# Short sets between long ones, projections dealt out by VectorE's time, and one copy for the values of a pair of heads

## The chip, the cores and the metric

The kernel runs on the 8 cores of one Trainium2 chip, each with the same program on its own half of one batch entry's query blocks. The metric is the device time of the slowest core in microseconds (us). TensorE (PE in the profile) multiplies matrices into PSUM, VectorE (DVE), ScalarE (ACT) and GpSimd (POOL) do the rest, and SyncE (SP) issues most of the transfers.

## The reference

One decoder block with two attention branches over the same 4096 tokens and 16 meta tokens:

```python
u = rmsnorm(h, pre_norm_g)
proj = u @ w_in
(cq, ckv, k_pe_raw, z_mla, fq, fk, fv, f_logit, z_fox, gate_a, gate_b) = split(proj)
q  = rmsnorm(cq)  @ w_uq          # MLA: 16 heads, 64 + 32 rotary
kv = rmsnorm(ckv) @ w_ukv         # MLA: keys 64, values 64
o_mla = causal_block_attention(q_m, k_m, v_mla, MLA_SCALE)
y_mla = (o_mla * silu(z_mla)) @ w_br_mla
cum = cumsum(log_sigmoid(f_logit + fox_forget_b))
o_fox = causal_block_attention(fq, fk, fv, FOX_SCALE, cum)   # 16 heads of 64
y_fox = (o_fox * silu(z_fox)) @ w_br_fox
mixed = (sigmoid(gate_a) * y_mla + sigmoid(gate_b) * y_fox) @ w_out
h = h + rmsnorm(mixed, post_norm_g)
```

## The kernel before

A core has 33 blocks of 128 keys (9 + 8 + 8 + 8 in key classes 0 to 3) and 16 own blocks of queries, in four sets of 512 queries, M = 0 to 3. The program has four stages: a preamble (norms, latent projections, rotary rows, and the projections of classes 0 to 2 for MLA pair 0), the attention, the branch products (`tensor_branches`), and the output.

**Attention.** It goes through 16 units: for each of 8 pairs of heads one MLA unit, then one FoX unit (`UNITS`). A unit goes through eight sets (`SETS`), each of them one M and one head. A set is cut into groups by `score_groups(M)`: 3, 7, 11 and 15 groups for M = 0, 1, 2, 3, so a unit has 72. A group is 1024 columns of scores on PE (L615), one exponential of 128x1024 on ACT (L790, `exp_done`) and 1024 columns of values on PE (L632), which come `LAG` = 3 groups after the scores. The scores have two buffers in PSUM (`ST`), so the scores of group n wait for the exponential of n - 2. The first and the third of the last three groups of each set hold diagonal blocks, which POOL masks (L1204) ahead of the values.

**End of a set.** With the last values of a set, VectorE runs `vector_norm`: transpose (L961), reciprocal (L963), transpose (L965) and product (L969), each waiting for the one before. Then POOL multiplies by the gate (L1238) into `OGS[M % 2]`, and after head 1 SP saves it. POOL runs these products and the masks in the order of the plan. The values' accumulator `OP` has two buffers, taken in turn by the sets.

**Projections in between.** `attention_plan` writes out one list that every engine follows. Between the groups it places the projections for later units, in parts of single matmuls. They leave PE into two PSUM buffers (`PJ`, taken in turn), and are copied out by VectorE (`vector_proj`; the helper `vector_copy` gives all copies line L823): keys and queries in two copies of 64x512, one per head, the values in two copies of 128x256, a gate z by ScalarE's tanh (L732) and one product (L914). VectorE follows the plan's order too, so a copy behind a `vector_norm` waits for it. A unit places this (columns on PE in brackets):

- MLA unit: FoX keys and values of classes 0 to 2, then FoX q and z of classes 0 to 2 (75,776). The first unit also has MLA class 3 and, after it, 17 steps of the cumulative sums ("cum": L642 to L648 on PE, `vector_cum` on VectorE).
- FoX unit: FoX class 3, `("weights", pair + 1)`, then MLA k, v, q, z of the next pair, class by class (57,600). An MLA k of 512 tokens is one matmul of 512 columns, a v four matmuls of 128, a q two times two of 512, a z eight of 512. A FoX k, q or z is eight of 512, a FoX v 32 of 128.
- The last FoX unit has class 3, `("weights", 8)` and the first 8 of the 64 branch products (`EARLY_BRANCH`, L588 and L590, 16 matmuls of 512; both `PJ` buffers are held until tanh L779 and product L984 are done).

**The planner's costs.** A projection costs its columns plus `COPY_COLS` = 2048 for each PSUM buffer that it fills. The total of a unit is dealt out evenly over its first 69 groups (`work`): after group `done` so much is placed that the sum reaches `total * done / work`. A part that overdraws the budget leaves less for the next group.

Of the kernel before, what the change touches and what calls it, by code (L numbers as in the profile page):

```python
# [75 lines left out]
    K_TOK[_c] = [(128 * _b, 512), (128 * _b + 512, 512)]  # L76
    V_BLK[_c] = [(_b, 4), (_b + 4, 4)]
CUM_STEPS = 17
COPY_COLS = 2048
LAG = 3  # L80
EARLY_BRANCH = 8
UNITS = [(mla, pair) for pair in range(8) for mla in (True, False)]
SETS = [(1, 0), (0, 0), (1, 1), (0, 1), (2, 0), (2, 1), (3, 0), (3, 1)]
RUNS = [(4 * r, min(4, NB - 4 * r)) for r in range(9)]
TURNS = NB + 6
kps_turn = {b0 + n + 4: r for r, (b0, n) in enumerate(RUNS)}
# [45 lines left out]
def attention_plan():  # L132

    plan = []
# [28 lines left out]
    def columns(items):  # L163
        out = 0
        for it in items:
            if it[0] == "cum":
                out += 512 + COPY_COLS
            elif it[0] not in ("weights", "latent_weights"):
                n, cols = matmuls(Proj(*it, None, None))
                out += n * cols + COPY_COLS * (2 if it[0] == "q" and it[1] else 1)  # L170
        return out

    def place(items, budget):
        while items and budget > 0:
            it = items[0]
            if not isinstance(it, Part):
                if it[0] in ("weights", "latent_weights"):
                    plan.append(items.pop(0))
                    continue
                if it[0] == "cum":  # L180
                    u = None
                    if it[1] >= 2:
                        u = (count["u"], count["b"] % 2)
                        count["u"] += 1
                        count["b"] += 1
                    plan.append(("cum", (it[1], u)))
                    items.pop(0)
                    budget -= 512 + COPY_COLS
                    continue
                p = proj(*it)  # L190
                items[0] = Part(p, 0, matmuls(p)[0])
            p, first, end = items[0]
            cols = matmuls(p)[1]
            each = matmuls(p)[0] // len(p.uses)
            k = min(end, first + -(-budget // cols), first - first % each + each)
            plan.append(("part", Part(p, first, k)))
            budget -= (k - first) * cols + (COPY_COLS if k % each == 0 else 0)
            items[0] = Part(p, k, end)
            if k == end:
                items.pop(0)  # L200
                plan.append(("proj", p))
        return budget

    def filler(at):
        mla, pair = UNITS[at]
        items = []
        if mla:
            if at == 0:
                items += of_class(True, 0, 3, "kvqz") + [("latent_weights", 1)]
                items += [("cum", k) for k in range(CUM_STEPS)]  # L210
            for c in range(3):
                items += of_class(False, pair, c, "kv")
            for c in range(3):
                items += of_class(False, pair, c, "qz")
        else:
            items += of_class(False, pair, 3, "kvqz")
            if pair < 7:
                items.append(("weights", pair + 1))
                for c in range(4):
                    items += of_class(True, pair + 1, c, "kvqz")  # L220
                if pair < 6:
                    items.append(("latent_weights", pair + 2))
            else:
                items += [("weights", 8)]
                items += [("branch", True, k // 4, k % 4, k) for k in range(EARLY_BRANCH)]
        return items

    late = []
    for at, (mla, pair) in enumerate(UNITS):
        plan.append(("unit", (mla, pair)))  # L230
        items = filler(at)
        total = columns(items)
        work = 72 * 23 // 24
        placed, done = 0, 0
        for M, head in SETS:
            slot_o = count["o"] % 2
            count["o"] += 1
            groups = score_groups(M)
            for gi, g in enumerate(groups):
                G = Group(count["n"], mla, pair, head, M, g, gi == 0, gi == len(groups) - 1, slot_o)  # L240
                count["n"] += 1
                plan.append(("score", G))
                if len(late) == LAG:
                    plan.append(("value", late.pop(0)))
                late.append(G)
                done += 1
                budget = min(total, -(-total * done // work)) - placed
                placed += budget - place(items, budget)
        place(items, 1 << 30)
    for G in late:  # L250
# [4 lines left out]
def build_program(known):  # L255
# [649 lines left out]
    def vector_proj(p, sz):  # L905
        u, b = p.uses[0]
        out = PJX[b]
# [17 lines left out]
        elif p.kind == "v":  # L925
            b0, nb = p.i
            tile = (VM if p.mla else VF)[:, b0:b0 + nb, :].rearrange("p b (k v) -> p b k v", v=64)
            pv = out.rearrange("p (b k v) -> p b k v", b=4, v=64)
            vector_copy(tile[:, :, 0, :], pv[:, 0:nb, 0, :], ("proj0", u))
            vector_copy(tile[:, :, 2, :], pv[:, 0:nb, 1, :], ("proj", u))  # L930
        elif p.kind == "q":
            if copied(p, u)[0] is dve_done:
                for h in range(2):
# [415 lines left out]

    def sync_outputs_back(which):  # L1350
        qs.wait_ge(values_done, last_score[which == 0, 7])
        for M in (2, 3):
            qs.wait_ge(og_saved[M % 2], (which == 0, 7, M))
        for pair in range(8):
            se.dma_start(out=(OGA, OGB)[which][:, pair, :], in_=ogd[which, pair, :, :]).then_inc(*oga_in[which].up(pair, 16))
# [105 lines left out]
```

## Time and profile before

| | |
|---|---|
| median of 3 runs | 2055.34 us (2055.21 to 2056.95) |
| the profiled execution, its time | 2059.13 us |
| its slowest core, first to last instruction | 2058.1 us (the others 2048.4 to 2055.8) |
| busy: PE, ACT, DVE, POOL | 91%, 65%, 45%, 23% |
| mean granted clock of TensorE, slowest core | 0.960 |

The profile is of one execution, on its slowest core. Every row below is of that core. A unit is taken from the start of its first exponential to that of the next unit's; so the 16 units lie between 167.1 and 1800.9 us. In rows of windows the columns are: the stretch, its length, the busy time of PE, of PE's weight loads, of DVE, ACT and POOL (each with a number of instructions), the granted clock as a share of full speed, the busy share of the DMA engines and the GB/s that they moved. The granted clock knows two levels, 1.2 and 2.4 GHz, so a share of 0.93 is a mean over time at either.

### The profile page before, as it was taken

What the parts mean: (1) busy time and instruction counts of PE and PEld (TensorE: products, weight loads), DVE (VectorE), ACT (ScalarE), POOL (GpSimd) and SP (SyncE); (2) the same over time, 40 slices, a digit from 0 to 9 for tenths busy, and PEclk for the clock granted to TensorE, in tenths of its full rate; (3) what the DMA queues carried; (4) which work ended last, traced back from release to release, by engine and by line L of the source; (5) the groups of instructions that cost most, each with busy time, mean ns of one, the idle gap of its engine ahead of it and who ended that gap; (6) DMA issues with size and microseconds to landing.
All of it is one profiled execution on the core that took longest, in us unless ns stands there. A gap on an engine that the chain in (4) does not pass through costs nothing.

```text
span 2058.1 us, 34616 instructions; the slowest of 8 cores (2048.4 to 2058.1 us)
## 1 busy us (share of the span) xinstructions
PE 1882.7 (91%) x11239; PEld 968.0 (47%) x11239; DVE 934.7 (45%) x1667; ACT 1343.7 (65%) x1569; POOL 463.9 (23%) x735
## 2 busy tenths in 40 slices
PE   2666998999899989999999999999989997999998
PEld 1443554465445535554554455445544653444443
DVE  4565435543554364345534643554355433121127
ACT  3774576877677767776776777677767775711123
POOL 4674112111111112121212121212020212012332
PEclk9897999999899989998999999999989998999999
DMA  5632001000100010001001010101010004054308
GB/s 150 165 110 40 21 5 28 17 6 6 26 17 9 3 29 15 9 7 26 18 6 29 4 20 4 29 4 20 4 29 4 11 15 109 4 136 90 64 15 292
DMA packets 47086, 82.08 MB, mean 40 GB/s; under 512 B 10816, under 2 KB 24640, under 8 KB 46720
## 3 DMA queue, kind: packets, MB, share of 16 engines
q1 hardware_dynamic: 32016, 56.43, 8.8%
q0 software_dynamic: 14896, 23.43, 7.7%
q8 instruction: 96, 1.57, 0.3%
q14 instruction: 78, 0.64, 0.1%
HBM read 85.17 MB, written 18.11 MB: 50 GB/s over the span
## 4 chain that ended last, share of the span: by engine, by line
PE 81%; DVE 8%; issue 4%; ACT 2%; DMA 2%; POOL 2%; SPq 0%; DVEq 0%; ACTq 0%; POOLq 0%
PE ST L615 22%; PE OP L632 22%; PE PJ L569 6%; PE PJ L564 6%; PE PJ L544 5%; DVE REGM L823 4%; PE PJ L573 3%; PE ST L677 2%; PE PJ L679 2%; PE OP L677 2%; PE ST L679 2%; PE PJ L485 2%; PE PJ L558 1%; DVE SM L961 1%; DVE SM L965 1%
## 5 line engine op out<-in xcount | busy, mean ns | idle before, releaser
L790 ACT ACTIVATE PTR<-ST 128x1024 bf16<-128x1024 f32 x1152 | 1153.6, 1024 | 437.9 <-PE ST L615 420.3
L615 PE MATMUL ST<-REGF 68*128 68x512 bf16 (+3 forms) x1344 | 361.3, 362 | 1.2
L632 PE MATMUL OP<-PTR,REGF 128*128 128x512 bf16 (+3 forms) x1344 | 360.3, 362 | 0.7 <-POOL PTR L1204 0.7
L615 PE MATMUL ST<-REGM 128*128 128x512 bf16 (+3 forms) x1344 | 346.6, 351 | 1.7 <-ACT PTR L790 0.6
L632 PE MATMUL OP<-PTR,REGM 128*128 128x512 bf16 (+3 forms) x1344 | 344.9, 350 | 0.0
L823 DVE CAST REGF<-PJ 64x512 bf16<-64x512 f32 (+3 forms) x352 | 187.8, 550 | 322.8 <-PE PJ L569 139.9
L1204 POOL TENSOR_SCALAR_AFFINE_SELECT PTR<-PTR 128x128 bf16<-128x128 bf16 (+1 forms) x256 | 105.0, 410 | 790.6 <-ACT PTR L790 786.6
L823 DVE CAST REGM<-PJ 64x512 bf16<-64x512 f32 (+3 forms) x318 | 168.4, 550 | 69.8 <-PE PJ L558 51.3
L632 PEld LDWEIGHTS OP<-PTR,REGF 128*128 128x128 bf16 x1344 | 128.6, 100 | 138.0 <-issue 22.0
L632 PEld LDWEIGHTS OP<-PTR,REGM 128*128 128x128 bf16 x1344 | 126.6, 98 | 124.9 <-issue 3.0
L615 PEld LDWEIGHTS ST<-REGF 68*128 68x128 bf16 x1344 | 124.3, 101 | 124.2 <-issue 34.1
L615 PEld LDWEIGHTS ST<-REGM 128*128 128x128 bf16 x1344 | 118.9, 98 | 111.3 <-issue 15.1
L961 DVE STREAM_TRANSPOSE SM<-OP 64x512 f32<-64x512 f32 x128 | 91.3, 713 | 148.7 <-PE OP L632 146.4
L569 PE MATMUL PJ<-WT,uT 128*128 128x128 bf16 x2112 | 152.3, 219 | 0.0
L569 PEld LDWEIGHTS PJ<-WT,uT 128*128 128x128 bf16 x2112 | 133.5, 98 | 35.8
L564 PE MATMUL PJ<-uT,WT 128*128 128x512 bf16 (+1 forms) x576 | 145.3, 362 | 0.0
L1238 POOL TENSOR_TENSOR SM<-SM,REGM 64x512 bf16<-64x512 f32 x64 | 74.0, 1156 | 280.0 <-DVE SM L969 279.8
L544 PE MATMUL PJ<-uT,WT 128*128 128x512 bf16 x488 | 133.4, 379 | 0.0
L1238 POOL TENSOR_TENSOR SM<-SM,REGF 64x512 bf16<-64x512 f32 x64 | 73.5, 1149 | 249.1 <-DVE SM L969 249.1
L969 DVE TENSOR_TENSOR SM<-OP,SM 64x512 f32<-64x512 f32 x128 | 88.1, 689 | 20.2 <-DVE SM L965 16.8
L965 DVE STREAM_TRANSPOSE SM<-R 64x512 f32<-64x512 f32 x128 | 90.4, 706 | 13.6 <-DVE R L963 0.2
L485 PE MATMUL PJ<-REGF,uT 128*128 128x176 bf16 (+1 forms) x264 | 50.4, 344 | 46.1 <-ACT uT L710 35.1
(168 smaller groups left out, 1642.7 us busy)
## 6 DMA issues: line engine op xcount, KB each, us to landing
REGF<-xl SPq DMA_DIRECT2D x33, 512.0 KB, 4.0
WT<-w_grp POOLq DMA_DIRECT2D x56, 256.0 KB, 7.0
og_rows<-SM SPq DMA_DIRECT2D x64, 128.0 KB, 1.7
REGM<-xl SPq DMA_DIRECT2D x16, 512.0 KB, 5.1
out<-REGF SPq DMA_DIRECT2D x22, 256.0 KB, 3.0
REGM<-og_rows SPq DMA_DIRECT2D x8, 512.0 KB, 9.0
REGF<-og_rows SPq DMA_DIRECT2D x8, 512.0 KB, 15.3
out<-SM SPq DMA_DIRECT2D x10, 256.0 KB, 3.2
```

The source lines that it names most:

```text
L485: t = te.matmul(PJX[b][:, c0:432], lhsT=uT[:, c, blk * 128:(blk + 1) * 128], rhs=WL[:, c, c0:432], start=(c == 0), stop=(c == 7))
L544: t = te.matmul(out, lhsT=(WZM if p.mla else WF["z"])[:, c, :], rhs=urhs(c, p.i), start=(c == 0), stop=(c == 7))
L564: t = te.matmul(out[:, 0:tn], lhsT=WF["k"][:, c, :], rhs=uT[:, c, t0:t0 + tn], start=(c == 0), stop=(c == 7))
L569: t = te.matmul(out[:, j * 128:(j + 1) * 128], lhsT=uT[:, cc, blk * 128:(blk + 1) * 128], rhs=WF["v"][:, cc, :], start=(cc == 0), stop=(cc ...
L615: t = te.matmul(ST[s][:, bank, at:at + n], lhsT=key_block(G, blk)[0:rows, :], rhs=query_tile(G)[0:rows, G.M * 512 + off:(G.M + 1) * 512], ...
L632: t = te.matmul(OP[G.slot_o][:, off:512], lhsT=value_block(G, blk), rhs=PT[G.n % 4][:, c0:c0 + n], start=(G.first and j == 0), stop=(G.las ...
L790: ae.activation(out=PT[it.n % 4], in_=ST[it.n % 2][:, :, :].rearrange("p a b -> p (a b)"), func=AF.Exp, scale=float(MLA_SCALE if it.mla el ...
L823: ve.tensor_copy(out=out, in_=in_).then_inc(*dve_done.up(*event))
L961: ve.transpose(out=RT[drow, :], in_=OP[G.slot_o][drow, :]).then_inc(*dve_done.up(("rt0",) + key))
L965: ve.transpose(out=RT[drow, :].rearrange("p (b c) -> p b c", c=32), in_=R16[drow, :].unsqueeze(2).broadcast_to([64, 16, 32])).then_inc(*dv ...
L1204: ge.affine_select(out=p, in_=p, pattern=[[0, len(at)], [1, 128]], compare_op=ALU.is_ge, fill=0.0, base=0, channel_multiplier=-1).then_inc ...
L1238: ge.tensor_tensor(out=OGS[slot][orow, :], in0=TMP[orow, :], in1=(SZM if it.mla else SZF)[orow, tok], op=ALU.mult).then_inc(*pool_done.up( ...
```

## The change

Three things change. The costs by which the planner deals out projections are given per kind, and a new cost, `NORM_COLS`, is charged when a set's `vector_norm` is placed, so that fewer projections follow it. The order of the sets is another one, in all units but the first `SETS`, in the first `SETS_0`; the 8 early branch products are `held` back until group `BRANCH_AFTER` = 24 of the last unit, and from there their cost is dealt out over the remaining 45 groups, beside the rest. And the values of both heads are copied in one instruction.

```diff
-COPY_COLS = 2048
+COPY_COLS = {"k": 3300, "v": 2000, "q": 3300, "z": 1640, "branch": 1640, "cum": 2048}
+NORM_COLS = 5600
+BRANCH_AFTER = 24
...
-SETS = [(1, 0), (0, 0), (1, 1), (0, 1), (2, 0), (2, 1), (3, 0), (3, 1)]
+SETS_0 = [(1, 0), (0, 0), (1, 1), (0, 1), (2, 0), (3, 0), (2, 1), (3, 1)]
+SETS = [(2, 0), (1, 0), (2, 1), (1, 1), (0, 0), (3, 0), (0, 1), (3, 1)]
...
-                out += n * cols + COPY_COLS * (2 if it[0] == "q" and it[1] else 1)
+                out += n * cols + COPY_COLS[it[0]] * (2 if it[0] == "q" and it[1] else 1)
...
-            budget -= (k - first) * cols + (COPY_COLS if k % each == 0 else 0)
+            budget -= (k - first) * cols + (COPY_COLS[p.kind] if k % each == 0 else 0)
...
-                items += [("branch", True, k // 4, k % 4, k) for k in range(EARLY_BRANCH)]
-        return items
+                held += [("branch", True, k // 4, k % 4, k) for k in range(EARLY_BRANCH)]
+        return items, held
...
-        items = filler(at)
-        total = columns(items)
+        items, held = filler(at)
+        total = columns(items) + NORM_COLS * len(SETS)
+        later = columns(held)
...
-        for M, head in SETS:
+        for M, head in SETS if at else SETS_0:
...
                 if len(late) == LAG:
-                    plan.append(("value", late.pop(0)))
+                    plan.append(("value", late[0]))
+                    placed += NORM_COLS if late.pop(0).last else 0
                 late.append(G)
                 done += 1
-                budget = min(total, -(-total * done // work)) - placed
+                if done == BRANCH_AFTER:
+                    items += held
+                budget = -(-total * done // work) - placed
+                if done >= BRANCH_AFTER:
+                    budget += later * (done - BRANCH_AFTER) // (work - BRANCH_AFTER)
                 placed += budget - place(items, budget)
...
-            vector_copy(tile[:, :, 0, :], pv[:, 0:nb, 0, :], ("proj0", u))
-            vector_copy(tile[:, :, 2, :], pv[:, 0:nb, 1, :], ("proj", u))
+            vector_copy(tile[:, :, 0:3:2, :], pv[:, 0:nb, :, :], ("proj", u))
...
-        for M in (2, 3):
+        for M in (0, 3):
             qs.wait_ge(og_saved[M % 2], (which == 0, 7, M))
```

The last hunk is in `sync_outputs_back` and names the sets that are now the last in each `OGS` buffer.

## Rows read from the trace of the kernel before

**Rows 1.** The page of the slowest core: busy time, share of the span, instructions.

```profile
PE 1882.7 (91%) x11239; PEld 968.0 (47%) x11239; DVE 934.7 (45%) x1667; ACT 1343.7 (65%) x1569; POOL 463.9 (23%) x735
```

**Rows 2.** Windows cut at the units (MLA, FoX, MLA, FoX, pairs 6, 7), and the rest.

```profile
167.10:298.10 131.00, 112.69 (x708) 58.51 (x706) 59.21 (x105) 78.98 (x81) 28.16 (x36) 0.91 0.13 25
298.10:399.50 101.40, 92.39 (x524) 45.24 (x522) 56.29 (x99) 74.13 (x79) 17.84 (x28) 0.97 0.09 17
399.50:494.50 95.00, 94.86 (x642) 52.31 (x640) 38.69 (x69) 73.22 (x76) 17.79 (x28) 1.00 0.06 13
494.50:597.40 102.90, 94.80 (x524) 46.13 (x522) 56.39 (x99) 74.15 (x78) 17.82 (x28) 0.93 0.09 16
...
1484.40:1587.70 103.30, 94.85 (x524) 46.20 (x522) 56.39 (x99) 74.20 (x79) 17.83 (x28) 0.93 0.09 16
...
1682.70:1800.90 118.20, 105.82 (x567) 50.88 (x565) 30.40 (x51) 77.88 (x83) 18.89 (x30) 0.94 0.22 54
1800.90:2058.10 257.20, 249.35 (x1158) 112.98 (x1156) 83.17 (x124) 55.46 (x120) 67.89 (x94) 0.99 0.48 120
```

**Rows 3.** Waits of PE in the FoX unit 494.5:597.4: total, times, longest.

```profile
PE PJ L554 <- DVE REGM L823: 4.5, 5, 1.9
PE PJ L550 <- DVE REGM L823: 1.9, 1, 1.9
```

**Rows 4.** Windows inside that FoX unit.

```profile
530.00:540.00 10.00, 8.89 (x28) 3.21 (x26) 4.56 (x13) 4.10 (x4) 1.15 (x1) 0.54 0.65 109
548.00:556.00 8.00, 6.03 (x27) 2.57 (x27) 6.34 (x12) 4.80 (x5) 1.15 (x1) 0.81 0.01 3
...
584.00:590.00 6.00, 4.48 (x25) 1.99 (x23) 4.65 (x11) 3.97 (x5) 1.15 (x1) 1.00 0.00 0
```

**Rows 5.** Groups by shape, whole span: busy, mean ns of one, idle before.

```profile
L823 DVE CAST REGM<-PJ 64x512 bf16<-64x512 f32 x174 | 119.6, 687 | 59.5 <-PE PJ L558 51.3 <-PE PJ L550 4.1
...
L823 DVE CAST REGM<-PJ 128x256 bf16<-128x256 f32 x116 | 42.3, 415 | 3.4 <-PE PJ L554 2.1
...
L914 DVE SCALAR_TENSOR_TENSOR REGF<-SM,PJ 128x512 bf16<-128x512 f32 x32 | 22.0, 687 | 102.4 <-ACT SM L732 102.4
```

**Rows 6.** Timeline, end of a set: start, length, engine, what.

```profile
403.38 0.60 PE L632 MATMUL OP<-PTR,REGF 128*128 128x384 bf16 x4
...
404.08 0.71 DVE L961 STREAM_TRANSPOSE SM<-OP 64x512 f32<-64x512 f32 x1 [6.56 <-PE OP L632]
...
406.12 0.69 DVE L969 TENSOR_TENSOR SM<-OP,SM 64x512 f32<-64x512 f32 x1 [0.17 <-DVE SM L965]
...
407.03 1.15 POOL L1238 TENSOR_TENSOR SM<-SM,REGF 64x512 bf16<-64x512 f32 x1 [0.83 <-DVE SM L969]
...
408.32 0.29 POOL L1204 TENSOR_SCALAR_AFFINE_SELECT PTR<-PTR 128x128 bf16<-128x128 bf16 x1
...
409.10 1.94 ACT L790 ACTIVATE PTR<-ST 128x1024 bf16<-128x1024 f32 x2 [0.49 <-PE ST L615]
```

**Rows 7.** Timeline of PE in the last unit, from one branch product to the next.

```profile
1733.98 0.81 PE L590 MATMUL PJ<-uT,WT 128*128 128x512 bf16 x3
...
1735.06 0.60 PE L632 MATMUL OP<-PTR,REGF 128*128 128x512 bf16 x2
...
1735.93 0.60 PE L632 MATMUL OP<-PTR,REGF 128*128 128x512 bf16 x2
```

**Rows 8.** Timeline of DVE at the same place.

```profile
1735.64 0.69 DVE L984 SCALAR_TENSOR_TENSOR REGM<-SM,PJ 128x512 bf16<-128x512 f32 x1 [5.01 <-ACT SM L779]
```

**Rows 9.** Waits of PE in the last FoX unit, 1682.7:1800.9.

```profile
PE PJ L588 <- DMA WT<-w_grp: 12.1, 1, 12.1
```

**Rows 10.** Waits of PE in the first MLA unit, 167:298.

```profile
PE PJ L648 <- DVE REGF L1041: 7.0, 1, 7.0
PE PJ L642 <- DVE REGF L1001: 5.3, 1, 5.3
PE PJ L648 <- DVE REGF L823: 4.9, 3, 2.7
```

More of the change, by code:

```diff
@@ L166, in columns @@
             if it[0] == "cum":
-                out += 512 + COPY_COLS
+                out += 512 + COPY_COLS["cum"]
             elif it[0] not in ("weights", "latent_weights"):
                 n, cols = matmuls(Proj(*it, None, None))
-                out += n * cols + COPY_COLS * (2 if it[0] == "q" and it[1] else 1)
+                out += n * cols + COPY_COLS[it[0]] * (2 if it[0] == "q" and it[1] else 1)
         return out
@@ L187, in place @@
                     items.pop(0)
-                    budget -= 512 + COPY_COLS
+                    budget -= 512 + COPY_COLS["cum"]
                     continue
@@ L205, in filler @@
         mla, pair = UNITS[at]
-        items = []
+        items, held = [], []
         if mla:
```

## The prediction

> **What bounds the kernel now.** I read the page first: PE is busy for 1882.7 of 2058.1 us, the next engine, ScalarE, for 65% [rows 1]. So only three things can move the time: columns on PE (the change adds none), idle time of PE, and time at the lower clock. To see where these lie I cut the span at the units [rows 2]. An MLA unit takes 95.0 us with 0.14 us of idle PE at a granted clock of 1.00: nothing can be won there, only lost. A FoX unit has fewer columns (205,056 of scores, values and projections against 223,232) and takes longer, 102.9 us: PE idles 102.9 - 94.8 = 8.1 us, and the clock is 0.93. Those two make up the excess: the MLA unit's pace is 223,232 / 95.0 = 2350 columns per us, at which 205,056 take 87.3 us, and 102.9 - 8.1 - 0.07 x 102.9 = 87.6. I take 87.6 us as a FoX unit without stalls.
>
> The waits say who is late: in the FoX unit PE waits for VectorE's copies of MLA projections, 4.5 us ahead of L554 alone [rows 3]. VectorE is busy for only 56.4 of 102.9 us there [rows 2], so it is not too slow, but asked at the wrong times. The windows inside the unit show four clusters, three of them in [rows 4]; they follow the ends of sets. With `SETS` as it is, sets end (last values, so `vector_norm`) at groups 3 (the last set of the unit before), 10, 13, 20, 23, 34, 45 and 60; the MLA projections, which load VectorE most per column, start at about group 19 (FoX class 3 costs 36,864 of a total of 131,328, dealt out over 69 groups), and the stalls come at 23, 34, 45 and 60. A norm holds VectorE from 404.08 to 406.81, 2.73 us with its gaps [rows 6], and an MLA k asks for two copies, 1.37 us [rows 5], every 2560 / 1903 = 1.35 groups of about 1.0 us. A norm in the middle of such a run has no slack to fit in.
>
> The clock: 8.9 of 10 us busy at 0.54 after the first cluster, 0.81 around the second (1.97 us idle), but 1.00 at the last, where 1.52 of 6 us were idle [rows 4]. So pieces under about 1.5 us have cost no clock here.
>
> **The change, part by part.** *Costs of the planner.* A FoX unit's new total is 40,116 (FoX class 3) + 113,684 (MLA) + 8 x 5600 = 198,600, or 2878 per group. A norm is worth 1.95 groups without projections. Such a group takes PE 0.87 us (1735.06 to 1735.93 in rows 7) and ScalarE 1.94 - 1.02 = 0.92 us [rows 6], so 1.8 us are kept free of a norm's 2.73. An MLA k (512 + 3300) gets 1.32 groups, as before; a v (512 + 2000) 0.87 instead of 1.35; q and z about as before. New norms are at 3, 14, 21, 32, 39, 42, 57, 60: at most two close together, and 3 and 14 in FoX class 3, which has columns enough to hide them. Following the plan's order by hand through the MLA part with 1.41 us per pair of copies, 2.73 per norm and 0.69 per v, I find PE late for a `PJ` buffer three times, 0.65 us at the second v of class 0 (norm 21), 0.4 at that of class 1 (norm 32), 0.95 at the first q of class 3 (norms 57 and 60). Before, the four clusters cost 8.1 us.
>
> *A new wait.* From the start of a set's last values to a mask queued on POOL behind that set's gate product there are 408.61 - 403.38 = 5.2 us [rows 6]. Norm 32 now has a set of 7 groups behind it, whose first mask (34) is wanted five groups later; these have 2 k and perhaps a v in them, 5 x 0.87 + 0.65 = 5.0 us, and z's product (0.69, rows 5) may stand ahead of the norm. I take 0.6 us there. At norm 14 the five groups hold a z, over 6 us: nothing. In MLA units the FoX columns make them over 6 us too. Sum for a FoX unit: 0.65 + 0.4 + 0.95 + 0.6 + 0.4 for what I can't place = 3.0 us, all in pieces under 1 us, so no loss of clock: 87.6 + 3.0 = 90.6. The TensorE page of the Trainium skill ("TensorE: Matmul & The Clock Gate", A second HAM failure mode) says that short idles between groups of matmuls, if frequent, make the clock swing between its levels. The rows at 584 speak against it for pieces of this size, those at 548 for it; by that rule the FoX unit would stay near 95, which is the second rival.
>
> *MLA units.* Total 172,496, 2500 per group, so a norm leaves 2.24 groups without projections, in which ScalarE (0.92) is slower than PE (0.87) by 0.05 us. PE has room before that shows: with two `ST` buffers it runs about half a microsecond ahead. 8 x 2.24 x 0.05 = 0.9 us is the upper bound per unit, 0 the lower; I take 0.1.
>
> *One copy for the values.* The merged form isn't in the trace. Lower bound 0.415 us (as if 512 elements cost what 256 do), upper bound 0.83 (no gain); nearest are 64x512 casts and 128x512 products from PSUM, both 0.687 [rows 5], which I take: 0.14 us less, 11 times in a FoX unit. That is 1.6 us of VectorE, in the stretches where it is late; it is in the working above. Elsewhere it is hidden.
>
> *Order of the sets.* M = 2 first needs q and keys of class 2 at a unit's start. The last projections end by group 69, q of class 2 about two groups before, its copy 1.4 us later: ready in time, cost 0. If that cover were gone, it would be 1.4 us per unit. Bias rows, weights and the gates' saves are ordered as before; SP's `sync_outputs_back` waits for the sets that now end last, at the same place.
>
> *First unit* (131.0 us, 18.3 idle). Its largest waits are for the chains of the cumulative sums [rows 10]. New: 243,048 / 69 = 3522 per group. Step 1 of cum comes at group 9, ahead of norm 10, where it stood behind it, which takes up to 2.7 us off the 5.3; the split chain (7.0) and the waits on saved rows (4.9) stay. -3, between -8 and +4.
>
> *Last unit* (118.2; 12.1 us wait for the branch weights). `held` comes in at group 24, but class 3 is far from done: without branches the total is 84,916, 1231 per group, and with norms 3, 14 and 21 only 12,000 of 40,116 are placed by then. At 1231 + 1748 it ends at group 35, and only then come `("weights", 8)` and, with budget left, the first branch matmul in the same slot. So the 12.1 us wait for the weights [rows 9] comes as before, 14 groups later, with its loss of clock. What is new is the pace: 2979 per group against 1722. After a branch product (16 matmuls and 1640) the next one follows after one group, once even in the same slot, where two groups lay between before. The three matmuls from 1733.98 are issued by 1734.6 (0.21 us each at 2.4 GHz), VectorE's product ends at 1736.33: 1.7 us [rows 7, 8]; one group covers 0.87, so each costs 0.85 us and the one without a group 1.7. Stepping the budget through groups 36 to 69 gives five and one (one restart is covered by a norm): 5 x 0.85 + 1.7 = 6 us. With 0.7 for early groups in which ScalarE is slower: +6.7, between 0 (they hide) and +12 (with a loss of clock).
>
> **The sum**, against the profiled execution:
> - five FoX units (pairs 1 to 5) 102.9 to 90.6: -61.5; pair 6, 103.3 to 90.9: -12.4
> - pair 0's FoX unit: 101.4 - 9.0 idle - 3.0 clock + 3.0 = 92.4: -9.0
> - first unit -3.0, last unit +6.7, seven MLA units +0.7
> - preamble, branches and output as before: 0
>
> Together -78.5. The execution took 2059.1 us for a span of 2058.1; the median is 3.8 below it. 2055.3 - 78.5 = **1977 us**.
>
> **Rivals.**
> 1. *Clean* (0.17): all stalls of the FoX units go, at 87.8, the branch products don't wait, the first unit gains 6. -(5 x 15.1 + 15.5 + 12.0 + 6) = -109: 1946. For it: VectorE is half idle there. Against it: only 1.8 of 2.73 us are kept free.
> 2. *Half* (0.15): the stretches kept free are too short, half of the idle time stays and one fall of the clock (3.4 us) with it: FoX units at 87.6 + 4 + 3.4 = 95. -(5 x 7.9 + 8.3 + 5) - 3 + 7.4 = -48: 2007. For it: a norm and a pair of copies together are 4.1 us, and the hand working takes every start as exact.
> 3. *Slower* (0.05): the masks. If POOL's gate product regularly holds the next set's mask for longer than PE has work, in all units and not one place of the FoX ones, PE stalls twice in each of 15 units; with 2 us each and 1.7 us of lost clock that is 111 us against 90 won: 2055 + 20 = 2075. It decides from about 3 us lost per place, which the rows allow only if VectorE is also 1.4 us or more behind at the norm. Against it: five groups are 5 us or more everywhere.
> 4. *Nothing* (0.02): the idle time only changes its name, masks and copies in place of copies: 2055.
>
> **How the numbers follow.** My forecast has 0.61, with 1962 to 1995 as its own range. The range reaches over the clean case and up to the half one: 1944 to 2010. A difference of 0.2% (4 us) is what a measurement can tell here. Faster 0.93, same 0.02, slower 0.05.
>
> **What would show it.** FoX units between 88 and 93 us with granted clock 1.00; MLA units at 95 to 96; waits of PE on L823 under 2.5 us per FoX unit, and a wait on L1204 of about half a microsecond near group 34; a single wait for w_grp of 8 to 13 us in the last unit, some 15 us later in it than before, and waits of L588 on L984 that weren't there; value copies of 128x512 at 0.69. I am wrong if falls of the clock stay in the FoX units, or if MLA units grow by more than 1 us.

## The result, and the profile after

The changed kernel takes 2028.1 us (median of 4 runs, 2025.56 to 2030.92) beside 2056.14 us of the kernel before: a ratio of 0.9861, with a 95% interval of 0.9843 to 0.9879. It is 1.4% faster, clear of the interval though under 2%, where the forecast said 3.8%. The profiled execution has a span of 2026.6 us, so 31.5 us less than before where the sum said 78.5.

The page of its slowest core (core 5), to set beside [rows 1]:

```profile
PE 1867.0 (92%) x11239; PEld 949.9 (47%) x11239; DVE 921.4 (45%) x1523; ACT 1338.7 (66%) x1569; POOL 463.5 (23%) x735
```

The windows of the same core, cut at the units as in [rows 2] (first MLA unit; FoX unit of pair 0; MLA and FoX units of pair 1; MLA unit of pair 2; FoX unit of pair 6; MLA unit of pair 7; last unit; the rest):

```profile
169.90:296.00 126.10, 112.36 (x709) 58.29 (x709) 57.38 (x95) 77.89 (x81) 26.52 (x33) 0.92 0.14 26
296.00:389.90 93.90, 89.94 (x524) 44.10 (x523) 55.25 (x88) 73.71 (x78) 18.90 (x30) 1.00 0.09 18
389.90:488.90 99.00, 96.72 (x642) 51.39 (x640) 38.14 (x62) 73.32 (x76) 16.81 (x27) 1.00 0.06 12
488.90:582.80 93.90, 89.82 (x524) 44.20 (x523) 55.25 (x88) 73.68 (x77) 18.56 (x30) 1.00 0.08 18
582.80:682.20 99.40, 96.82 (x642) 51.47 (x641) 38.16 (x62) 73.37 (x77) 17.14 (x27) 1.00 0.06 12
1453.90:1547.80 93.90, 89.82 (x524) 44.19 (x523) 55.25 (x88) 73.60 (x77) 17.88 (x28) 1.00 0.09 18
1547.80:1645.40 97.60, 96.68 (x642) 51.50 (x641) 38.15 (x62) 73.25 (x76) 15.71 (x24) 1.00 0.03 8
1645.40:1768.20 122.80, 107.62 (x563) 49.78 (x561) 30.47 (x49) 76.05 (x81) 18.95 (x30) 0.94 0.19 52
1768.20:2026.60 258.40, 249.31 (x1158) 113.00 (x1156) 82.71 (x124) 55.47 (x120) 68.67 (x94) 0.99 0.48 119
```

Read it unit by unit. The FoX units fell from 102.9 to 93.9 us and their granted clock is 1.00, as forecast, but not to 90.6. The MLA units, in which nothing could be won, rose from 95.0 to 99.0 and 99.4; the last of them, pair 7's, to 97.6. (The cut at 167.1 us in [rows 2] is a table load, 1.28 us long, ahead of the first exponential at 168.4; so the cuts before lie one exponential early. Cut like those after, the kernel before has 95.2 us in its MLA units, 101.3 and 102.8 in its FoX units (103.1 in that of pair 6), 130.7 in its first unit and 117.0 in its last.) And of these 4 us the windows show only half as idle PE: 99.00 - 96.72 = 2.3 against 0.1 before. The other half sits in PE's "busy" time, which for the same 642 instructions grew from 94.9 to 96.7. A matmul's end is modelled, 0.38 us for one that the next follows after 0.21, so a gap up to some 0.16 us between two of them shows as busy. The time between the starts of two scores, less their columns at 2.4 GHz, shows it; below I call that the excess of a group.

PE's waits in the FoX unit 488.9:582.8 (total, times, longest), beside [rows 3]:

```profile
PE PJ L563 <- DVE REGM L832: 1.8, 3, 0.9
PE PJ L553 <- DVE REGM L832: 1.3, 1, 1.3
PE OP L641 <- DVE SM L977: 0.4, 1, 0.4
PE PJ L567 <- DVE REGM L832: 0.2, 1, 0.2
```

and in the MLA unit 582.8:682.2, where PE had 0.1 us of idle in all before:

```profile
PE OP L641 <- POOL PTR L1212: 1.4, 1, 1.4
PE ST L624 <- ACT PTR L799: 0.7, 2, 0.3
PE OP L641 <- DVE SM L977: 0.3, 2, 0.2
```

**What a stretch without projections costs.** This is the timeline around group 14 of an MLA unit, where a norm is placed and two groups have no projections behind them:

```profile
793.97 0.94 PE L578 MATMUL PJ<-WT,uT 128*128 128x128 bf16 x14
...
794.75 0.59 PE L624 MATMUL ST<-REGM 128*128 128x512 bf16 x2
...
795.50 1.94 ACT L799 ACTIVATE PTR<-ST 128x1024 bf16<-128x1024 f32 x2 [0.62 <-PE ST L624]
...
795.62 0.59 PE L624 MATMUL ST<-REGM 128*128 128x512 bf16 x2
...
796.05 0.59 PE L641 MATMUL OP<-PTR,REGM 128*128 128x512 bf16 x2
...
796.66 0.59 PE L624 MATMUL ST<-REGM 128*128 128x512 bf16 x2
```

The scores that start at 794.75 are read by an exponential that starts at 795.50 (0.75 later), lasts 1.02, and the next scores into the same buffer start at 796.66, 0.14 after it. That round trip, 1.91 us for two groups, is longer than PE's own 2 x 0.87 (794.75 to 795.62). It isn't the pace of ScalarE (0.92 for a group) that binds but the latency of the loop, from the second group without projections on, with no head start.

**What the mask at group 3 waits for.** POOL at the border of two units, and PE's wait there:

```profile
582.12 0.60 POOL L1179 DMA_DIRECT2D WT<-w_ukv  x1 [0.33 <-issue]
582.72 0.55 POOL L1180 DMA_DIRECT2D WT<-w_uq  x1
585.74 0.37 POOL L1187 TENSOR_SCALAR WT<-WT 128x64 bf16<-128x64 bf16 x1 [2.47 <-PE PJ L573]
586.22 0.59 POOL L1173 DMA_DIRECT2D WT<-w_grp  x1
586.82 0.54 POOL L1212 TENSOR_SCALAR_AFFINE_SELECT PTR<-PTR 128x384 bf16<-128x384 bf16 x1
```

```profile
587.51 0.60 PE L641 MATMUL OP<-PTR,REGF 128*128 128x384 bf16 x4 [1.39 <-POOL PTR L1212]
```

The load of the next pair's latent weights (`pool_latent_weights`: two transfers, a wait for them, a sign change, one more transfer) stands ahead of the mask of the FoX unit's last group. POOL is idle for 2.47 us in its middle, but the mask is queued behind it. (The row names PE as what ended that gap; in the order alone the same gap is 2.56 us and put down to the landing of w_uq.) Before, it was the other way round. POOL at the same border, behind the FoX unit of pair 0:

```profile
400.67 0.52 POOL L1204 TENSOR_SCALAR_AFFINE_SELECT PTR<-PTR 128x384 bf16<-128x384 bf16 x1 [1.62 <-ACT PTR L790]
...
401.30 0.60 POOL L1171 DMA_DIRECT2D WT<-w_ukv  x1
```

The mask ran first. What swapped the two is in the diff, but not among the three things that the change was said to be: the budget lost its cap, `min(total, ...)`. The load is the last item of the list and costs nothing. With the cap the budget is 0 from group 69 on, and the load is placed at the unit's end, behind group 72; without it the budget is above 0 again at group 70, and the load is placed there, ahead of the scores and the mask of group 72. That is worked out from `attention_plan` in both kernels; no run puts back the cap alone. But the kernel with the new order of the sets alone, which keeps the cap, has no wait of PE for a mask in any of these seven MLA units, and the kernels without the cap have one in each of six, unless the load was moved.

**The worst wait for VectorE**, DVE and PE around group 45 of the FoX unit, where my hand working had none:

```profile
540.99 0.71 DVE L969 STREAM_TRANSPOSE SM<-OP 64x512 f32<-64x512 f32 x1 [1.56 <-PE OP L641]
...
543.92 0.72 DVE L969 STREAM_TRANSPOSE SM<-OP 64x512 f32<-64x512 f32 x1 [0.19 <-PE OP L641]
...
546.52 1.40 DVE L832 CAST REGM<-PJ 64x512 bf16<-64x512 f32 x2
```

```profile
545.55 0.38 PE L567 MATMUL PJ<-REGM,WT 128*128 128x512 bf16 x1
548.06 1.02 PE L553 MATMUL PJ<-uT,WT 128*128 128x512 bf16 x4 [1.26 <-DVE REGM L832]
```

An MLA q fills two buffers and is copied out only when both are full. The budget cut its second filling in two, at groups 41 and 44 (L567 at 545.55 is the last piece), so both norms, 39 and 42, came ahead of all four instructions that empty the two buffers, and z's first matmul waited for the first two of these.

**The last unit**, waits of PE (beside [rows 9]), and a restart of a branch product in the same slot:

```profile
PE PJ L597 <- DMA WT<-w_grp: 8.2, 1, 8.2
PE PJ L597 <- DVE REGM L992: 6.2, 6, 2.0
```

```profile
1721.65 0.38 PE L599 MATMUL PJ<-uT,WT 128*128 128x512 bf16 x1
1723.98 0.59 PE L597 MATMUL PJ<-REGM,WT 128*128 128x512 bf16 x2 [1.95 <-DVE REGM L992]
```

Six waits, 6.2 us: the forecast's 6 us to within what it said, and the wait for the weights came 14 groups later, as it said too.

**Where the forecast gain went**, spans in us (in brackets the kernel before, cut like the one after):

| | before | forecast | after |
|---|---|---|---|
| start to the first exponential | 167.1 (168.4) | 167.1 | 169.9 |
| first unit | 131.0 (130.7) | 128.0 | 126.1 |
| FoX unit of pair 0 | 101.4 (101.3) | 92.4 | 93.9 |
| FoX units of pairs 1 to 6, each | 102.9, pair 6 103.3 (102.8, 103.1) | 90.6, pair 6 90.9 | 93.9 to 94.2 |
| MLA units of pairs 1 to 6, each | 95.0 to 95.1 (95.2) | 95.2 | 98.8 to 99.4 |
| MLA unit of pair 7 | 95.0 (95.2) | 95.1 | 97.6 |
| last unit | 118.2 (117.0) | 124.9 | 122.8 |
| after it | 257.2 | 257.2 | 258.4 |

Of the 47 us that are missing, some 26 are in the MLA units and 22 in the seven FoX units. The rest nearly cancels.

### The profile page after: what moved, and what is told of

The parts are those of the page before. It is cut to its first block, busy times and chain, and to the rows that moved or that the text cites. A ratio compares the mean times of both kernels' runs of the same rounds, so it can differ in the third digit from the quotient of the medians.

```text
span 2026.6 us, 34438 instructions; the slowest of 8 cores (2020.1 to 2026.6 us)
## 1 busy us (share of the span) xinstructions
PE 1867.0 (92%) x11239; PEld 949.9 (47%) x11239; DVE 921.4 (45%) x1523; ACT 1338.7 (66%) x1569; POOL 463.5 (23%) x735
## 4 chain that ended last, share of the span: by engine, by line
PE 77%; DVE 9%; issue 5%; ACT 4%; DMA 3%; POOL 2%; SPq 0%; DVEq 0%; ACTq 0%; POOLq 0%
PE ST L624 20%; PE OP L641 19%; PE PJ L578 6%; PE PJ L573 5%; PE PJ L553 5%; DVE REGM L832 3%; PE PJ L582 3%; PE OP L686 2%; PE ST L688 2%; PE PJ L688 2%; PE ST L686 2%; PE PJ L494 2%; ACT PTR L799 2%; DVE SM L969 1%; DVE SM L973 1%
## 5 line engine op out<-in xcount | busy, mean ns | idle before, releaser
L832 DVE CAST REGF<-PJ 64x512 bf16<-64x512 f32 (+2 forms) x280 | 183.3, 655 | 459.1 <-PE PJ L573 187.7
L641 PE MATMUL OP<-PTR,REGF 128*128 128x512 bf16 (+3 forms) x1344 | 343.9, 348 | 11.2 <-POOL PTR L1212 8.7
L624 PE MATMUL ST<-REGF 68*128 68x512 bf16 (+3 forms) x1344 | 344.4, 348 | 4.2 <-ACT PTR L799 0.9
L1212 POOL TENSOR_SCALAR_AFFINE_SELECT PTR<-PTR 128x128 bf16<-128x128 bf16 (+1 forms) x256 | 104.1, 407 | 756.8 <-ACT PTR L799 751.5
L641 PEld LDWEIGHTS OP<-PTR,REGF 128*128 128x128 bf16 x1344 | 123.9, 97 | 140.1 <-issue 19.1
L624 PEld LDWEIGHTS ST<-REGF 68*128 68x128 bf16 x1344 | 117.5, 97 | 131.6 <-issue 42.3
L832 DVE CAST REGM<-PJ 64x512 bf16<-64x512 f32 (+3 forms) x253 | 162.9, 653 | 22.5 <-PE PJ L567 14.1
L578 PEld LDWEIGHTS PJ<-WT,uT 128*128 128x128 bf16 x2112 | 131.0, 98 | 36.4
L578 PE MATMUL PJ<-WT,uT 128*128 128x128 bf16 x2112 | 144.8, 219 | 0.0
L573 PE MATMUL PJ<-uT,WT 128*128 128x512 bf16 (+1 forms) x576 | 137.2, 361 | 0.1
L553 PE MATMUL PJ<-uT,WT 128*128 128x512 bf16 x488 | 128.5, 379 | 8.8 <-DVE REGM L832 8.8
L969 DVE STREAM_TRANSPOSE SM<-OP 64x512 f32<-64x512 f32 x128 | 91.3, 713 | 55.0 <-PE OP L641 52.9
## 6 DMA issues: line engine op xcount, KB each, us to landing
og_rows<-SM SPq DMA_DIRECT2D x64, 128.0 KB, 1.7
```

What stands on the lines that cost most here:

```text
L553: t = te.matmul(out, lhsT=(WZM if p.mla else WF["z"])[:, c, :], rhs=urhs(c, p.i), start=(c == 0), stop=(c == 7))
L573: t = te.matmul(out[:, 0:tn], lhsT=WF["k"][:, c, :], rhs=uT[:, c, t0:t0 + tn], start=(c == 0), stop=(c == 7))
L578: t = te.matmul(out[:, j * 128:(j + 1) * 128], lhsT=uT[:, cc, blk * 128:(blk + 1) * 128], rhs=WF["v"][:, cc, :], start=(cc == 0), stop=(cc ...
L624: t = te.matmul(ST[s][:, bank, at:at + n], lhsT=key_block(G, blk)[0:rows, :], rhs=query_tile(G)[0:rows, G.M * 512 + off:(G.M + 1) * 512], ...
L641: t = te.matmul(OP[G.slot_o][:, off:512], lhsT=value_block(G, blk), rhs=PT[G.n % 4][:, c0:c0 + n], start=(G.first and j == 0), stop=(G.las ...
L832: ve.tensor_copy(out=out, in_=in_).then_inc(*dve_done.up(*event))
```

## The experiments

Eleven kernels ran, each in three rounds beside the kernel before. None leaves any of the computation out. A ratio is that to the kernel before on the same chip. Unit times are of the slowest core of one profiled execution.

**The merged copy alone.** Edit, in the kernel before:

```diff
-            vector_copy(tile[:, :, 0, :], pv[:, 0:nb, 0, :], ("proj0", u))
-            vector_copy(tile[:, :, 2, :], pv[:, 0:nb, 1, :], ("proj", u))
+            vector_copy(tile[:, :, 0:3:2, :], pv[:, 0:nb, :, :], ("proj", u))
```

> The kernel before with one part of the change: a pair's values leave PSUM in one copy. If the stalls of the FoX units are VectorE's alone (my account), each v gives back 0.15 us where VectorE is behind, so the FoX units lose some 0.5 to 1.5 us of their 8 us of idle PE, MLA units stay at 95.2 us, and the whole is 4 to 12 us shorter. Rival: the copy's saving falls between stalls and is hidden: no change within 4 us. The merged copy itself should take 0.69 us.

Measured: 2059.34 us, ratio 1.0015 (0.9987 to 1.0042), FoX units of pairs 1 to 6 102.5 to 103.1 us. The copy costs what was expected:

```profile
L823 DVE CAST REGF<-PJ 128x512 bf16<-128x512 f32 x64 | 44.2, 691 | 135.6 <-PE PJ L569 135.4
```

So it is hidden: the rival holds. In a FoX unit VectorE is about 1 us less busy in the kernels with the merged copy (55.3 to 55.4 instead of 56.1 to 56.4) and no unit is the shorter for it.

**The costs alone.** Edit, in the changed kernel: old order (and `(2, 3)` in `sync_outputs_back`), branch products in `items`, two copies. The budget stays without its cap.

```diff
-SETS_0 = [(1, 0), (0, 0), (1, 1), (0, 1), (2, 0), (3, 0), (2, 1), (3, 1)]
-SETS = [(2, 0), (1, 0), (2, 1), (1, 1), (0, 0), (3, 0), (0, 1), (3, 1)]
+SETS_0 = SETS = [(1, 0), (0, 0), (1, 1), (0, 1), (2, 0), (2, 1), (3, 0), (3, 1)]
...
-                held += [("branch", True, k // 4, k % 4, k) for k in range(EARLY_BRANCH)]
+                items += [("branch", True, k // 4, k % 4, k) for k in range(EARLY_BRANCH)]
```

> The kernel before with the new planner costs alone (5600 per norm and the costs per kind; old order of the sets, branch products not held back, two copies for the values). Theory: what the MLA units lost in the changed kernel (95.2 to 99.1 us) comes from the groups that a norm's cost leaves without projections, so they are 98 to 99.5 us here too, with the old order. Rival: the order of the sets did it, and MLA units stay at 95.2 to 95.8 here. FoX units by both: 93 to 97 us, since the norms at groups 20 and 23 stand closer than in the new order. Whole: 2025 to 2045 us by the theory, 2000 to 2015 by the rival.

Measured: 2002.2 us, ratio 0.9728 (0.9711 to 0.9745), so less than the whole change takes. Windows of an MLA unit and a FoX unit:

```profile
575.20:674.10 98.90, 96.46 (x642) 51.48 (x640) 38.77 (x69) 73.36 (x76) 17.11 (x27) 1.00 0.06 12
...
674.10:765.40 91.30, 89.45 (x524) 44.05 (x523) 56.12 (x99) 73.82 (x78) 18.80 (x30) 1.00 0.09 18
```

The MLA units' loss (98.1 to 98.9) is there in the old order of the sets: the theory holds against its rival. Of the loss, 1.1 to 1.8 us in each of pairs 1 to 6 is a wait for the mask behind the load, which this kernel has too; the unit of pair 7, without it, takes 97.1. But the total undercut what both had said, for the FoX units were 91.3 to 91.7 where I had written 93 to 97. The costs without the new order are better for FoX units than with it.

**The order alone.** Edit, in the kernel before: the new `SETS_0` and `SETS`, and `(0, 3)` in `sync_outputs_back`.

> The kernel before with the new order of the sets alone (old costs, branch products not held back, two copies). Theory: MLA units stay within 0.7 us of 95.2, because no group there is left without projections but the last three; rival: they grow to 98 or more by the order alone. FoX units keep VectorE's stalls, as nothing is kept free for a norm, but lose the crowded pair at 20 and 23: 98 to 103 us. Whole: 2025 to 2060 us by the theory.

Measured: 2026.25 us, ratio 0.9842 (0.9818 to 0.9865). MLA units 95.4 to 95.5, as expected, and FoX units of pairs 0 to 6 94.6 to 99.5, most of them below the 98 that was expected at least. Two FoX units of the same program and core, and an MLA unit between:

```profile
593.60:689.10 95.50, 95.03 (x642) 52.33 (x641) 38.48 (x69) 73.37 (x77) 17.99 (x29) 1.00 0.06 12
494.10:593.60 99.50, 93.42 (x524) 46.10 (x522) 56.30 (x99) 74.05 (x77) 17.70 (x28) 0.95 0.08 17
689.10:783.70 94.60, 88.55 (x524) 44.50 (x522) 56.30 (x99) 73.83 (x78) 17.69 (x28) 1.00 0.08 18
```

Both FoX units idle 6.1 us (99.50 - 93.42, 94.60 - 88.55). They differ by 4.9 us in what the clock did, 0.95 and 1.00. By itself the order helps; I read it so, that it breaks up the pair of norms at 20 and 23, whose stall brought the longest fall of the clock. So the order and the costs each win against the kernel before (33 and 57 us by the medians), and together they win 28. Some 7 to 8 of the missing us are the six waits for the mask, which the order alone, with its cap, doesn't have; without them the two together would be about as good as the order alone (0.9829 with the load moved, below), and still far behind the costs alone.

**The whole change in the old order.** Edit, in the changed kernel: `SETS_0 = SETS` and `(2, 3)` as in the costs alone, nothing else.

> The changed kernel with the old order of the sets, all else as changed. Theory: the new order puts six of a FoX unit's norms (21, 32, 39, 42, 57, 60) into the MLA projections, where VectorE has no slack, the old one four (23, 34, 45, 60), and the close pairs into FoX class 3; so FoX units fall from 93.9 to 91-91.7 us, MLA units by 0.5, and the whole is 2000 to 2008 us, as with the costs alone (2002). Rival: what lies between 2002 and 2028 is the held back branches or the merged copy, and this kernel stays above 2018.

Measured: 2000.47 us, ratio 0.9722 (0.9707 to 0.9738). FoX units 91.2 to 91.9, MLA units 98.1 to 98.9. It agrees with the costs alone to 2 us, so the merged copy and the held back branch products together don't move the total. The new order costs 28 us beside the new costs. The runs show that it is the order; why is read from the plan and the waits and wasn't tried apart. With norms paid for, what seems to matter is how many of them fall among the MLA projections: four in the old order (23, 34, 45, 60), with 3, 10, 13 and 20 among FoX class 3, which with the norms' cost now reaches to group 22; six in the new one (21, 32, 39, 42, 57, 60). Excess of the FoX units of pair 2: 8.7 us in the changed kernel, where groups 25, 36, 37, 45 and 65 wait for copies with 4.2 of it; 5.9 in the costs alone, where groups 28, 41 and 52 do with 1.9.

**No cost for norms.** Edit: `NORM_COLS = 0` in the changed kernel.

> The changed kernel with NORM_COLS = 0: new order and costs per kind, nothing kept free for norms. Theory: MLA units lose the stretches without projections (97 to 98 us, the wait at group 3 stays), FoX units get VectorE's stalls back in part, 94 to 98 us with falls of the clock; whole 2015 to 2045. If the keeping free were of no use in FoX units either, they would be 92 to 93 us and the whole below 2010.

Measured: 2036.99 us, ratio 0.9897 (0.9879 to 0.9914). An MLA and two FoX units:

```profile
592.20:689.60 97.40, 95.20 (x642) 52.13 (x640) 38.14 (x62) 73.65 (x76) 17.08 (x27) 1.00 0.06 12
495.30:592.20 96.90, 92.06 (x524) 45.15 (x523) 55.42 (x88) 73.67 (x78) 18.63 (x30) 0.96 0.10 17
689.60:784.70 95.10, 90.33 (x524) 44.79 (x523) 55.41 (x88) 73.52 (x77) 18.85 (x30) 0.98 0.10 18
```

The total is as the theory has it, the units to within 0.6 us, but for the MLA unit of pair 7 (95.4). Against the changed kernel the seven FoX units are 1.8 us longer in the mean (93.4 to 96.8, against 93.9 to 94.2), the MLA units of pairs 1 to 6 1.8 us shorter (96.7 to 97.8, against 98.8 to 99.4), and the two nearly cancel. What is left of the changed kernel's 9 us lead is in the first unit (132.7 against 126.1) and the last (127.4 against 122.7).

**No cost for norms in MLA units.** Edit, in the changed kernel:

```diff
-        total = columns(items) + NORM_COLS * len(SETS)
+        norm_cols = 0 if mla and at else NORM_COLS
+        total = columns(items) + norm_cols * len(SETS)
...
-                    placed += NORM_COLS if late.pop(0).last else 0
+                    placed += norm_cols if late.pop(0).last else 0
```

> The changed kernel with a norm's cost of 0 in the MLA units of pairs 1 to 7, and 5600 elsewhere as it is. Theory: the stretches without projections go, and with them some 2 us per MLA unit; the wait for a mask at group 3 (1.1 to 1.5 us in units 2 to 12) stays, as it has another cause. MLA units 96.5 to 97.3 us, FoX units as in the changed kernel, 93.9: whole 12 to 18 us shorter than the changed kernel, 2010 to 2016 us. Rival (the order of the sets costs it): MLA units stay near 99 us and the whole within 4 us of 2028.

Measured: 2012.98 us, ratio 0.9781 (0.9764 to 0.9798); a profiled span 14.2 us below that of the changed kernel. The MLA unit of pair 7 is back at 95.4 us, five of the others are at 96.7 to 97.8 (one, with a fall of the clock, at 100.0), the FoX units at 93.9 to 94.2:

```profile
580.20:678.00 97.80, 95.30 (x642) 52.17 (x641) 38.16 (x62) 73.71 (x77) 17.20 (x28) 1.00 0.06 12
678.00:772.20 94.20, 89.82 (x524) 44.17 (x522) 55.26 (x88) 73.71 (x78) 18.95 (x30) 1.00 0.09 18
```

That settles the MLA units' first part: the groups without projections. The wait at group 3 stays, 1.2 to 2.8 us.

**The latent weights' load, behind group 6, then behind group 46.** Edit, in the changed kernel (6 in the first, 46 in the second):

```diff
-                if pair < 6:
-                    items.append(("latent_weights", pair + 2))
...
+                if mla and 0 < pair < 7 and done == 6:
+                    plan.append(("latent_weights", pair + 1))
                 if done == BRANCH_AFTER:
```

> The changed kernel, but the load of the next pair's latent weights (two transfers, the wait for them and the sign change on POOL) stands behind group 6 of the next MLA unit instead of at the end of the FoX unit. Theory: PE's wait of 1.1 to 1.5 us at group 3 of the MLA units is for the mask of the FoX unit's last group, which stands on POOL behind that load; it goes, MLA units of pairs 1 to 6 come to 97.6 us as that of pair 7 (which has no such load before it) and the whole is 6 to 10 us shorter. Rival: the mask waits for a norm's gate product, and the wait stays.

Measured: 2026.32 us, ratio 0.9847 (0.9832 to 0.9863): no gain. The wait at group 3 was gone and one of 1.4 to 2.0 us had come at group 12, with MLA units at 99.1 to 99.8. POOL there:

```profile
596.22 0.37 POOL L1187 TENSOR_SCALAR WT<-WT 128x64 bf16<-128x64 bf16 x1 [5.30 <-DMA WT<-w_uq]
596.70 0.59 POOL L1173 DMA_DIRECT2D WT<-w_grp  x1
597.30 0.96 POOL L1212 TENSOR_SCALAR_AFFINE_SELECT PTR<-PTR 128x128 bf16<-128x128 bf16 x2
```

The cause was right and my place was wrong: the two masks of groups 9 and 11 now stand behind the load, one directly behind the other. Hence the second run.

> The changed kernel with the load of the latent weights behind group 46 of the next MLA unit, in the longest stretch without a mask (groups 40 to 51). With the load behind group 6 the wait moved from group 3 to group 12, where the masks of groups 9 and 11 are due. If the wait is for masks behind the load, it is gone now from both places: MLA units 97.4 to 97.8 us as that of pair 7, six of them 1.2 to 1.8 us shorter, whole 2016 to 2021 us. Rival: whatever stands on POOL, PE waits once per unit for about as long, and the whole stays within 4 us of 2028.

Measured: 2022.89 us, ratio 0.9829 (0.9797 to 0.986). All seven MLA units at 97.6 to 97.8, and no wait for L1212 in the window 582.3:680.1. As expected in the units; the total is 2 us above the forecast figure, on a chip on which the kernel before was slower too (2060.87). Its lead over the changed kernel, 0.9829 against 0.9861, is within the two intervals, so that this is a gain rests on the units.

**The branch weights early.** Edit, in the changed kernel: `("weights", 8)` at the head of the last unit loads the first pair alone, `("weights", 9)` behind class 3 the other two.

```diff
+            items += [("weights", 8)] if pair == 7 else []
             items += of_class(False, pair, 3, "kvqz")
...
-                items += [("weights", 8)]
+                items += [("weights", 9)]
...
-                for at in range(3):
+                for at in ((0,), (1, 2))[it - 8]:
```

> The changed kernel, but the first pair of branch weights is loaded at the start of the last unit, when its buffer is already free; the other two pairs stay where they are. Theory: the wait of 8 to 12 us ahead of the first early branch product is the whole landing of a late load, and goes with its loss of clock (5 to 7 us at half speed): last unit 122 to 109-113 us, whole 9 to 14 us shorter. Waits on L992 for VectorE's product of the product before (0.8 us each, one of 2) stay. Rival: the weights aren't what the product waits for (the outputs of the MLA branch are), and the wait stays in part.

Measured: 2017.98 us, ratio 0.9806 (0.9788 to 0.9823). The wait for w_grp is gone, the last unit is 112.3 us (122.8), and the restarts are what they were:

```profile
PE PJ L598 <- DVE REGM L993: 6.2, 6, 2.0
```

**All that the runs speak for.** Edit, in the changed kernel: old order, norm cost 0 in MLA units of pairs 1 to 7, the latent load behind group 46, the branch weights early, and `"branch": 4600`.

> What the runs so far speak for, together: costs per kind, 5600 per norm in the FoX units and the first unit, 0 in the other MLA units, the old order of the sets, one copy for the values, the load of the latent weights behind group 46, the first branch weights at the start of the last unit, and a cost of 4600 instead of 1640 behind an early branch product, so that two groups lie between two of them. If the causes add up: MLA units 95.3 to 95.8 us, FoX units 91.2 to 91.9, the last unit 103 to 107, whole 1966 to 1976 us. Rival: with the MLA units dense again the FoX units or the last unit lose what is won; whole 1980 or more.

Measured: 1974.21 us, ratio 0.9571 (0.9552 to 0.9590), 4.3% below the kernel before and some 60 us below the changed one by the two ratios (54 by the medians, which are of different chips). An MLA unit, a FoX unit and the last unit:

```profile
576.30:671.70 95.40, 95.17 (x642) 52.09 (x640) 38.22 (x62) 73.72 (x77) 17.74 (x28) 1.00 0.07 12
671.70:762.90 91.20, 89.42 (x524) 44.11 (x522) 55.41 (x88) 73.83 (x77) 17.83 (x28) 1.00 0.09 19
1604.60:1711.50 106.90, 103.91 (x563) 48.68 (x560) 30.56 (x49) 75.72 (x81) 19.00 (x30) 1.00 0.22 60
```

Each is where it was expected, and so is the total: the causes add up. The cost of 4600 behind a branch product had no run of its own.

**Half of a norm's cost.** Edit: the same with `NORM_COLS = 2800`.

> The same with 2800 instead of 5600 per norm. It asks how much has to be kept free in the FoX units. If 5600 keeps free more than is needed (stretches without projections cost 0.2 us each), FoX units are 90 to 91.2 us and the whole up to 8 us shorter than with 5600; if it is needed, VectorE's stalls come back, FoX units are 92 us or more and the whole is 5 to 25 us longer.

Measured: 1986.67 us, ratio 0.9635 (0.9619 to 0.9651). FoX units 92.7 to 93.0 us instead of 91.2 to 91.9, with 4.5 us idle instead of 1.8; the first unit 3 us longer. So 2800 keeps too little free among the MLA projections, where a stall costs more than the stretch. Whether a cost between the two, or one above 5600, would be better wasn't tried.

## Why the prediction was wrong

Its direction held, its size did not: 31.5 of 78.5 us of span, and the time lies above the range. By its own steps:

**What bounds the kernel** held. PE's idle time and the clock in the FoX units were the thing to win, and their clock is 1.00 in all seven. The worry that short idles would keep the clock swinging, with the Trainium skill's rule beside it ("TensorE: Matmul & The Clock Gate", A second HAM failure mode), did not come true here: pieces of up to 1.3 us, 4 us in a unit, and no fall. The trace disagrees with that rule at this size; in the order alone, with pieces of 1.7 to 2.4 us, the clock fell in some units and not in others.

**The step that failed most is "MLA units", taken at 0.1 us each, with 0.9 as its upper bound.** It was +3.6 to +4.2, +2.4 for pair 7 (98.8 to 99.4 and 97.6 against 95.2, cut alike): outside the bound that I gave. Two mechanisms, both tried apart:
- The bound reckoned with rates, 0.92 against 0.87 us, and half a microsecond of head start. The trace has a round trip of 0.75 + 1.02 + 0.14 = 1.91 us for two groups, against 1.74, and the head start isn't there. Eight norms leave 26 groups of a unit without projections instead of 14. By their excess, single stretches cost 0.19, the double ones at 39 to 43 and 57 to 61 0.75 each instead of 0.1 (with 0.17 of waiting for `OP`, released by VectorE), the last three groups 0.8 instead of 0.6. No cost for norms in MLA units gave back 2.2 us in the unit of pair 7, which has no other trouble.
- That weights are "ordered as before", at no cost, was false. The change also drops the cap of the budget, which neither the description of the change nor the prediction mentions; so the load of the latent weights moved from behind group 72 to group 70, and the mask of group 72 stood behind it in POOL's queue. That cost 1.1 to 1.5 us in six units; behind group 46 it costs none. I had looked for a mask behind POOL's products and not behind POOL's transfers, though the prediction's own price of a mask (5.2 us) was about that queue.

**"FoX unit = 90.6" failed by 3.3 us.** Of its terms, the waits for copies were forecast as 0.65 + 0.4 + 0.95 (at the groups about 25, 37 and 65) and came as 0.88, 0.69 + 0.19 and 0.23. At group 45 there was one of 1.26 that I had not found: I placed a q's copies each behind its own filling, where the code copies both behind the second. The mask at 34 (0.6) didn't come. Idle was 4.1 in all, against 3.0. The larger miss is what doesn't show as idle: the floor of 87.6 left no room for the round trip, and the 25 groups without projections have an excess of 2.5 to 2.9 us.

**The one copy** was priced at 0.687 us (0.687 to 0.691 measured) and its use at 1.6 us of VectorE "in the stretches where it is late"; alone it moved nothing.

**"Order of the sets, cost 0"** asked only whether M = 2 finds its operands ready. It does. But the order also moved the close norms out of FoX class 3 into the MLA projections, and I had the two lists of groups side by side without comparing them with the same costs: beside the new costs it takes back 28 us, 2.6 per FoX unit, 0.3 to 1.0 per MLA unit, 3.4 in the last unit and none in the first; 1.5 of it lie ahead of the first exponential, where the change does nothing. That the close norms are the cause is my reading; the last unit, which has no MLA projections, lost too.

**First unit**: -3.0 forecast, -4.6 measured, inside its range. **Last unit**: +6.7 forecast, +5.7 measured (both cut alike); the waits for L992 as worked out, the weights' wait 8.2 instead of 12.1 us on this core.

Of the rivals, "half" (2007) was nearest in time, but not by its mechanism: the clock did not fall and the FoX units came out at 94, not 95. The range lacked a case in which the kept-free stretches themselves cost.

## What to carry to other kernels

Time kept free on one engine for another is not free: price it by the round trip of the tightest loop that remains (here scores, exponential, scores over two buffers), not by the rates of its engines, and keep it free only where the other engine has no slack. When a schedule's cost model and its order change together, compare the orders under the new costs: each of the two won here alone, and together they won half of what the costs alone did. A cap or a clamp that goes is a change too: where the budget lost its `min`, a load that costs nothing moved by two groups, ahead of a mask. A queue that waits for a transfer holds all that stands behind it, so a load belongs in the longest stretch in which its queue owes nobody anything.

## What the runs showed of the hardware

- Clock: PE idle in pieces of up to 1.3 us, 4.1 us in 93.9, left the granted clock at 1.00; 6.1 us of idle with pieces of 1.7 to 2.3 us gave 0.95 in one unit and 1.00 in another of the same program and core. The fall cost 4.9 us between these two. With no cost for norms in MLA units, one wait of 2.2 us left an MLA unit at 1.00 (97.8 us), and one of 2.8 us came with 0.98 (100.0 us).
- Gaps of up to about 0.16 us between matmuls appear as busy PE: 1.8 us per MLA unit grew that way (94.9 to 96.7 busy for the same 642 matmuls).
- Six loads of 256 KB, issued together, made PE wait 12.1 us on the slowest core before (7.5 to 9.4 on the other seven) and 8.2 us on the slowest core after (6.9 to 9.2 over the eight): a price that differs by core and execution.
